# Reordering the last two experts of a streamed mixture-of-experts layer

### What does this kernel compute?

```python
x = layer_norm(DEEPNORM_ALPHA * x + h, ln1_g, ln1_b)
# top-4 experts per token, softmax gates
xb = ht_pad[tok]                       # the tokens of one expert
gu = xb @ w_gu[e] + b_gu[e]            # 1024 x 2048
gate = jnp.minimum(gu[:, :D_FF], SWIGLU_LIMIT)
up = jnp.clip(gu[:, D_FF:], -SWIGLU_LIMIT, SWIGLU_LIMIT)
act = (up + 1) * (gate * jax.nn.sigmoid(SWIGLU_ALPHA * gate))
ys = act @ w_down[e] + b_down[e]       # 1024 x 1024
# scaled by the gates and summed over the experts of each token
x = layer_norm(DEEPNORM_ALPHA * x + h, ln2_g, ln2_b)
```

### What was edited?

For the last pair (experts 30 and 31) the pieces are loaded, and the products done, in the order gate/up 30, gate/up 31, down 30, down 31. Expert 30's down pieces are loaded one by one. The activation and the gate matrices of this pair get room in ring pieces that are already used. The transposes of expert 31 stand in the middle of down 30, and the filling matmuls go. Expert 30 is combined by itself, with 64 rows of the contraction for each output half. Expert 31's down weights come in another layout (all rows of the first 512 output columns, then of the second); each output half is summed in two parts, even k in one half of the array's columns and odd k in the other, each half is copied to SBUF as 128 rows when it is done, and the combination adds the two parts by its contraction. The branch now stands between expert 30's combination and expert 31's down projection.

```diff
@@ unit: size of a load
-    if g < FIRST_ONES or e == NE - 1:
+    if g < FIRST_ONES or e == NE - 1 or (e == NE - 2 and j >= KD):
         size = 1
@@ rooms
+        act_of = {NE - 2: room(ENDING)[:, 0:512], NE - 1: room(ENDING)[:, 512:1024]}
+        spread_of = room(ENDING)[:, 1024:1536].rearrange("p (t i j) -> p t i j", t=NT, i=4)
+        spreadT_of = room(ENDING)[:, 1536:2048].rearrange("p (t h q) -> p t h q", t=NT, h=2)
+        ye_of = [room(ENDING + 1)[:, h * 512:(h + 1) * 512] for h in range(2)]
@@ SyncE
-            for e in range(HALVES // PER, NE):
-                for j in range(HALVES % PER if e == HALVES // PER else 0, PER):
+            order = [(e, j) for e in range(HALVES // PER, NE - 2) for j in range(PER)][HALVES % PER:]
+            order += [(e, j) for js in (range(KD), range(KD, PER)) for e in (NE - 2, NE - 1) for j in js]
+            for e, j in order:
@@ ScalarE
+            for h, ps in enumerate((down_ps, up_ps)):
+                act.wait_ge(last_down, h + 1)
+                act.activation(ye_of[h], ps[:, :], ACT.Copy).then_inc(last_rows, 1)
             root(NT)
             root(NT + 1)
@@ TensorE
-                elif ahead:
-                    keep_busy(turn_ps, 11)
+            def last_pair():
+                q, n = NE // 2 - 1, NE - 2
+                first, second = ring_spot(n), ring_spot(n + 1)
+                pe.wait_ge(xg_ready, 2 * q)
+                gate_up(0, n, first)
+                pe.wait_ge(spreadT_ready, q + 1)
+                pe.wait_ge(ye_ready, n + 1)
+                pe.wait_ge(ye2_ready, n + 1)
+                for t in range(NT):
+                    for half in range(2):
+                        combine(t, half, False)
+                turn_act(n)
+                open_gate_up(1, n + 1)
+                gate_up(1, n + 1, second)
+                def between():
+                    turn_act(n + 1)
+                    turn_spread(q, spread_of, 2)
+                down(n, 0, n, first, act_of[n], between)
+                pe.wait_ge(spreadT_ready, q + 2)
+                pe.wait_ge(ye_ready, n + 2)
+                pe.wait_ge(ye2_ready, n + 2)
+                for t in range(NT):
+                    for half in range(2):
+                        part = slice(CAP * half, CAP * half + CAP)
+                        pe.matmul(wide[:, 2 * t + half, :], spreadT_of[part, t, 0, :], ye[half][part, :],
+                                  start=False, stop=False, skip_group_check=True)
+            def last_half(h, part):
+                ps = (down_ps, up_ps)[h]
+                if part == 0:
+                    pe.matmul(ps[0:CAP, :], select(1, NE - 1), bias3[:, 2 * D + h * 512:2 * D + (h + 1) * 512],
+                              start=True, stop=False, skip_group_check=True)
+                w, got, count, freed = ring_spot(NE - 1)(KD + 2 * h + part)
+                pe.wait_ge(got, count)
+                for k in range(4 * part, 4 * part + 4):
+                    i = k % 2
+                    mm = pe.matmul(ps[CAP * i:CAP * i + CAP, :], act_of[NE - 1][:, k % 4, k // 4, :],
+                                   w[:, (k % 4) * 512:(k % 4 + 1) * 512], start=(k == 1), stop=(k >= KD - 2),
+                                   skip_group_check=True)
+                if part == 1:
+                    mm.then_inc(last_down, 1)
+            def last_combine(t, h):
+                pe.matmul(wide[:, 2 * t + h, :], spreadT_of[:, t, 1, :], ye_of[h], start=False, stop=True,
+                          skip_group_check=True).then_inc(moe_done, 1)
+            last_pair()
             with pe.If(over > CAP):
...
-            pe.wait_ge(ye_ready, NE + 1)
-            pe.wait_ge(ye2_ready, NE + 1)
+            pe.wait_ge(actT_ready, NE)
+            last_half(0, 0)
+            last_half(0, 1)
+            last_half(1, 0)
+            pe.wait_ge(last_rows, 1)
+            last_combine(0, 0)
+            last_half(1, 1)
+            last_combine(1, 0)
+            pe.wait_ge(last_rows, 2)
             for t in range(NT):
-                for half in range(2):
-                    combine(t, half, True).then_inc(moe_done, 1)
+                last_combine(t, 1)
@@ VectorE, end
             last_stats(0, 0)
+            last_stats(1, 0)
             last_stats(0, 1)
             variance(0)
-            last_stats(1, 0)
             last_stats(1, 1)
@@ laid_out
+    elif name == "w_last":
+        a = given["w_down"][0][NE - 1].reshape(KD, P, 2, 512).transpose(1, 2, 0, 3)
```

More of the change, by code:

```diff
@@ L90 @@
 NORM2 = NE * PER % HALVES
+ENDING = NORM2 + 1
 def home(name):
@@ L137, in landings, with build_layer @@
     return at
-def build_layer(nc, x, x_t, w_in, columns, b_v, sinks, b_gates, w_o_attn, w_pool_mix, w_o_pool, w_out, ln1_g, ln1_b,
+def build_layer(nc, x, x_t, w_last, w_in, columns, b_v, sinks, b_gates, w_o_attn, w_pool_mix, w_o_pool, w_out, ln1_g, ln1_b,
                 w_router, b_router, w_gu, biases, w_down, ln2_g, ln2_b, out):
@@ L214, in build_layer @@
         bias_raw = room(GATES, 2)[0:3 * NE, 0:3 * D]
+        act_of = {NE - 2: room(ENDING)[:, 0:512], NE - 1: room(ENDING)[:, 512:1024]}
+        act_of = {x: a.rearrange("p (f h j) -> p f h j", f=4, h=2) for x, a in act_of.items()}
+        spread_of = room(ENDING)[:, 1024:1536].rearrange("p (t i j) -> p t i j", t=NT, i=4)
+        spreadT_of = room(ENDING)[:, 1536:2048].rearrange("p (t h q) -> p t h q", t=NT, h=2)
+        ye_of = [room(ENDING + 1)[:, h * 512:(h + 1) * 512] for h in range(2)]
+        ending_free = (NE - 2) * PER + ENDING + 1 - half_of(NE - 2, 0)[0] + 1
         ln2_gain, ln2_shift = room(NORM2)[:, 0:D], room(NORM2)[:, D:2 * D]
@@ L334, in build_layer @@
         ye2_ready = sem("ye2_ready")
+        last_down = sem("last_down")
+        last_rows = sem("last_rows")
         moe_done = sem("moe_done")
@@ L439, in span @@
                 return src[:, i * HALF:(i + n) * HALF]
+            last_v = w_last.rearrange("p h k n -> p (h k n)")
             def load(e, j, n):
                 pos = half_of(e, j)[0]
-                sp.dma_start(room(pos, n), span(e, j, n)).then_inc(half_full[pos], 16)
+                src = last_v[:, (j - KD) * HALF:(j - KD + n) * HALF] if e == NE - 1 and j >= KD else span(e, j, n)
+                sp.dma_start(room(pos, n), src).then_inc(half_full[pos], 16)
             def take_over(pos):
@@ L496, in _ @@
             sp.dma_start(ln_g, ln1_g[0].partition_broadcast(P)).then_inc(ln1_in, 16)
-            for e in range(HALVES // PER, NE):
-                for j in range(HALVES % PER if e == HALVES // PER else 0, PER):
[L500 to L503, removed]
+            order = [(e, j) for e in range(HALVES // PER, NE - 2) for j in range(PER)][HALVES % PER:]
+            order += [(e, j) for js in (range(KD), range(KD, PER)) for e in (NE - 2, NE - 1) for j in js]
+            for e, j in order:
+                first, size = unit(e, j)
+                if j == first:
+                    sp.wait_ge(half_free, PER * e + j + size - HALVES)
+                    load(e, j, size)
             sp.wait_ge(half_free, NE * PER - HALVES + 1)
@@ L703, in pair @@
                 take_rows(2 * q + 1, 1)
-            for q in range(NE // 2):
-                pair(q, more=(q < NE // 2 - 1))
+            for q in range(NE // 2 - 1):
+                pair(q)
+            take_sigmoid(NE - 2)
+            take_sigmoid(NE - 1)
+            act.wait_ge(spread_turned, NE // 2)
+            act.activation(spreadT_of, gate_ps[:, :].rearrange("p (t h q) -> p t h q", t=NT, h=2),
+                           ACT.Copy).then_inc(spreadT_ready, 1)
+            take_rows(NE - 2, 0)
             act.wait_ge(flag_ready, 1)
@@ L709, in _ @@
             with act.If(over > CAP):
+                act.wait_ge(down_done, NE)
+                act.sem_inc(ye_ready, 1)
                 take_gathered(NE // 2)
@@ L1091, in turn_act, with turn_spread @@
                 mm.then_inc(act_turned, 1)
-            def turn_spread(q):
+            def turn_spread(q, spread=spread, step=1):
                 pe.wait_ge(spread_ready, q + 1)
@@ L1098, in turn_spread, with down @@
                         mm = pe.transpose(gate_ps[:, (2 * t + h) * P:(2 * t + h + 1) * P],
-                                          spread[:, t, h:h + 2, :].rearrange("p i j -> p (i j)"), ident[:, :])
+                                          spread[:, t, step * h:step * h + 2, :].rearrange("p i j -> p (i j)"),
+                                          ident[:, :])
                 mm.then_inc(spread_turned, 1)
-            def down(n, i, e, spot):
+            def down(n, i, e, spot, acts=actT, middle=None):
                 pe.wait_ge(ye_ready, n + 1)
@@ L1116, in down @@
                 for k in range(KD):
+                    if k == KD // 2 and middle is not None:
+                        middle()
                     w, got, count, freed = spot(KD + k // 2)
@@ L1121, in down @@
                         part = CAP * (half ^ i)
```

(58 more changed lines are left out.)

### What does the profiler show before the change?

The page is one execution under the profiler, slowest core; times in us unless marked ns, Lnnn a source line. Parts: engine busy times, 40 slices in busy tenths (PEclk is TensorE's granted clock), DMA queues, the critical chain, the costliest instruction groups (busy, mean ns, idle before and its releaser), DMA issues.

```text
span 1108.1 us, 11104 instructions
## 1 busy us (share of the span) xinstructions
PE 1053.1 (95%) x4897; PEld 506.2 (46%) x4897; DVE 318.7 (29%) x541; ACT 101.6 (9%) x167; POOL 5.0 (0%) x17
## 2 busy tenths in 40 slices
PE   9999999999999999999989989989999989999995
PEld 7845445354545454544333434443433333343442
DVE  3798887421212121212111212121111212111114
ACT  0021112110101010101000101010101000000101
POOL 1000000000000000000000000000000000000000
PEclk9999999999999999999999998999999999999998
DMA  9925797999999999999999999999999999999992
GB/s 296 416 102 205 292 421 283 350 430 428 427 432 434 428 432 429 431 431 429 431 431 428 430 434 434 426 429 432 434 428 428 431 435 431 428 426 434 429 415 116
DMA packets 28787, 437.84 MB, mean 395 GB/s; under 512 B 3616, under 2 KB 4192, under 8 KB 6624
## 3 DMA queue, kind: packets, MB, share of 16 engines
q1 hardware_dynamic: 28336, 436.86, 93.5%
q10 hardware_dynamic: 400, 0.23, 0.1%
HBM read 435.80 MB, written 1.05 MB: 394 GB/s over the span
## 4 chain that ended last, share of the span: by engine, by line
PE 56%; DMA 38%; DVE 3%; SPq 2%; issue 1%; ACT 0%; DVEq 0%
DMA arena<-in_w_gu_dram 36%; PE bank L1077 24%; PE bank L1122 11%; PE bank L837 8%; PE wide L1060 4%; PE bank L1052 3%; DMA arena<-in_w_in_dram 3%; PE bank L971 1%; PE bank L1090 1%; PE bank L1110 1%; SPq L427 0%; PE bank L1098 0%; PE bank L948 0%; DVE xs L1510 0%; PE wide L818 0%
## 5 line engine op out<-in xcount | busy, mean ns | idle before, releaser
L1077 PE MATMUL bank<-arena,feat 128*64 128x512 f32 x2048 | 470.2, 607 | 38.7 <-DMA arena<-in_w_gu_dram 38.0
L1077 PEld LDWEIGHTS bank<-arena,feat 128*64 128x64 f32 x2048 | 206.1, 140 | 285.8 <-issue 178.8
L1122 PE MATMUL bank<-arena,work 128*64 128x512 f32 x1024 | 226.8, 595 | 0.5
L1638 DVE TENSOR_SCALAR work<-bank 128x512 f32<-128x512 f32 x32 | 22.1, 692 | 417.3 <-PE bank L1077 417.3
L1122 PEld LDWEIGHTS bank<-arena,work 128*64 128x64 f32 x1024 | 70.7, 137 | 140.9 <-issue 127.9
L1670 DVE COPY feat<-bank 64x512 f32<-64x512 f32 x32 | 22.0, 689 | 236.7 <-PE bank L1110 236.7
L837 PE MATMUL bank<-arena,work 128*128 128x512 f32 x144 | 63.9, 593 | 0.0
L686 ACT ACTIVATE bank<-work 128x512 f32<-128x512 f32 x32 | 19.2, 601 | 477.5 <-DVE work L1638 477.5
L1060 PE MATMUL wide<-feat,work 128*128 128x512 f32 x128 | 59.2, 605 | 0.9 <-DVE feat L1670 0.9
L1052 PEld LDWEIGHTS bank<-work,xs 128*128 128x128 f32 x480 | 54.7, 192 | 9.4 <-issue 9.4
L1052 PE MATMUL bank<-work,xs 128*128 128x128 f32 x480 | 57.6, 278 | 0.0
(11 more groups left out here) (176 smaller groups left out, 482.2 us busy)
## 6 DMA issues: line engine op xcount, KB each, us to landing
arena<-in_w_gu_dram SPq DMA_DIRECT2D x44, 4096.0 KB, 44.1
arena<-in_w_down_dram SPq DMA_DIRECT2D x22, 4096.0 KB, 45.2
arena<-in_w_gu_dram SPq DMA_DIRECT2D x18, 2048.0 KB, 17.4
arena<-in_w_gu_dram SPq DMA_DIRECT2D x32, 1024.0 KB, 15.7
arena<-in_w_down_dram SPq DMA_DIRECT2D x9, 2048.0 KB, 16.2
arena<-in_w_down_dram SPq DMA_DIRECT2D x16, 1024.0 KB, 21.5
arena<-in_w_in_dram SPq DMA_DIRECT2D x14, 1024.0 KB, 24.3
arena<-in_w_gu_dram SPq DMA_DIRECT2D x4, 3072.0 KB, 44.8
```

Source lines behind the costliest of these rows:

```text
L1077: mm = pe.matmul(ps[half * CAP:(half + 1) * CAP, :], xg[:, k, i, :], w[:, col:col + 512], start=(k == 0 and j == 3), stop=(last and j < 3))
L1122: mm = pe.matmul(down_ps[part:part + CAP, :], actT[:, k % 4, k // 4, :], w[:, (k % 2) * D + half * 512:(k % 2) * D + (half + 1) * 512], st ...
L1638: dve.tensor_scalar(gate_c, gate_ps[:, :], SW_LIMIT, None, ALU.min).then_inc(gate_clamped, 1)
```

### How long did it take before?

| what | value |
|---|---|
| median of 3 runs | 1108.73 us (1106.83 to 1109.86) |
| profiled execution | 1109.89 us, span 1108.1 us |
| PE busy | 1053.1 us (95%) |
| DVE busy | 318.7 us (29%) |
| ACT busy | 101.6 us (9%) |
| DMA, mean over the span | 395 GB/s, 437.84 MB |
| mean granted TensorE clock | 0.985 of full speed |

### Did it help?

Change in run time: +0.56%.

The changed kernel took 1115.12 us (median of 4 runs, 1114.27 to 1115.72), against 1109.12 us for the kernel before (4 runs): a ratio of 1.0056, 95% interval 1.0043 to 1.0069. It is slower by 6 us, above the range that was given. A ratio is estimated from all runs of both kernels and can differ by some ten-thousandths from the quotient of two medians.

What follows compares the result with a forecast made beforehand. The prediction took TensorE, not the weight stream, to bound the kernel where the change acts. Removing 2.48 us of filling matmuls and adding 1.84 us for expert 30's combination gave -0.6 us, so 1108.1 us, range 1106.0 to 1110.8 us.

Steps and rivals of the forecast that it cites:

- No new wait for weights from the new load order: Second gate/up product of the last pair: its pieces arrive by about 1067 us, so TensorE meets no new wait.
- The filling matmuls, 2.48 us, leave the path: Where TensorE waited for the last SwiGLU: eleven filling matmuls go, 2.48 us less, with half a down projection there instead.
- The wait for the copies, about 0.9 us, stays: Copies out of the down bank and their wait, about 0.9 us: not removed, now following expert 30.
- The 64-row combination takes 1.84 us because the halves of the array overlap: Expert 30's own combination, contracting over 64 rows in alternating array halves: added, 1.84 us against 3.67 for a full one.
- The last down projection by output halves keeps its matmuls, hides one copy, and its own combination costs 3.67 us again: Expert 31's down projection: same matmuls, one copy hidden behind its second half, then a combination of 3.67 us.
- Sum -0.6 us: Whole path: 2.48 us of filling matmuls removed, 1.84 us of expert 30's combination added, net -0.6 us.
- The branch, now without a wait to hide behind, costs a microsecond or more: TensorE's overflow branch: a microsecond or more, counted only in the strongest way to the other side, not in the sum.
- the case against the forecast: 64-row matmuls do not overlap and the branch costs: 3.67 + 1 against 2.48, about 1111 us; further stall, about 1113 us.

### Why was the prediction wrong?

The prediction was 1108.1 us with a range of 1106.0 to 1110.8; the kernel took 1115.12 us.

**The main cause: the overflow branch of TensorE, never taken, had been hidden and was exposed.** In the kernel before it stood behind the sixteen matmuls of the last down projection and ahead of a wait of 0.87 us for a copy, and removing it there changed nothing (1109.56 us against 1108.59 us, ratio 1.0006, interval 0.9994 to 1.0018). The change put it behind that wait, with only a combination of 1.99 us between the two. TensorE then stands idle for 4.14 us (1085.95 to 1090.09), and the clock falls: the 24 records of down projection behind it take 7.54 us instead of 5.37 us. That is 4.14 + 2.17 = 6.3 us. With the branch and the register load for it removed and nothing else, the changed kernel took 1109.25 us instead of 1115.12 us, ratio to the kernel before 1.0001 (0.9989 to 1.0013), with a granted clock of 1.00 at the same place. The reverse also holds: putting the waits ahead of the branch in the old kernel made it 1116.88 us (ratio 1.0078), with an idle time of 4.44 us.

**What the branch costs.** With the DMA engines 2 to 3% busy it took 3.7 us behind the copy (old kernel with the waits first), and 3.95 us from the wait to the next matmul (changed kernel with the end of the weight stream cut). In the changed kernel, with the DMA engines 43% busy, the same stretch from the wait took 6.13 us, so by that one run the rest of the stream adds some 2.2 us.

That the time goes into fetching code is a reading of the queues, and no edit separates the fetch from the rest of the branch. The code comes as packets of 16 KB on a queue that the profile calls instruction; in the whole span the changed kernel moves 40 of them and without the branch 39, the kernel before 41 and without the branch 39. In each run with the branch one starts near that place. The rows are of a quarter of a microsecond each: changed kernel from 1087.50 us, changed kernel with the stream cut from 1082.50, old kernel with the waits first from 1095.75, old kernel from 1091.00 (queue and kind, packets, MB, share of 16 engines):

```profile
q8 instruction: 1, 0.02, 26.9%
q8 instruction: 1, 0.02, 36.3%
q8 instruction: 1, 0.02, 24.4%
q8 instruction: 1, 0.02, 23.0%
```

In the first three the next matmul comes 2.5, 2.9 and 2.5 us after the packet starts. In the old kernel the packet starts at 1091.06 us, 2.0 us before the down projection ends and 3.1 us before the combination, so the fetch had the time that it takes in the others before TensorE needed what stands behind the branch. By the two packets of the changed kernel, the stream did not lengthen the part behind the packet but the part ahead of it: from the wait to the packet it is 3.6 us in the changed kernel and 1.0 us with the stream cut. Why the packet starts so late there is open.

The Trainium skill, in "Runtime: NRT & Kernel Launch", section "Instruction fetch mechanics", says that code is refilled in blocks of 16 KiB and that a taken branch whose target is outside the window of two pages forces a fetch before execution goes on.
**Point by point.**

- "No new wait for weights from the new load order": right. The gate/up product of expert 31 ran in 13.73 us without a wait, against 13.95 us before.
- "The filling matmuls, 2.48 us, leave the path": right. They are absent, and the activation of expert 31 is ready before the first half of expert 30's down projection ends.
- "The wait for the copies, about 0.9 us, stays": right, 0.88 us.
- "The 64-row combination takes 1.84 us because the halves of the array overlap": nearly right, 1.99 us against 3.67 us for the same matmuls over 128 rows. The Trainium skill, "TensorEngine Tiling (Array Packing)", section "When to Use Tiling", has 2x row tiling for a contraction of at most 64; the trace comes near to it, with a factor of 3.67 / 1.99 = 1.84.
- "The last down projection by output halves keeps its matmuls, hides one copy, and its own combination costs 3.67 us again": right. Without the branch, down projection and last combination together took 11.4 us (1088.18 to 1099.57), against 11.3 us before (7.66 + 3.67).
- "Sum -0.6 us", the fill taken away and the small combination added: right for what it counted. From the start of the second half of gate/up 30 to the end of the span, both at full clock there in these two profiles, the changed kernel without the branch takes 1109.6 - 1051.17 = 58.4 us and the old one without it 1110.6 - 1051.33 = 59.3 us: -0.8 us. In the timed runs that is below what the interval shows.
- "The branch, now without a wait to hide behind, costs a microsecond or more", named only in the case against the forecast: this is the step that failed. The sum had no term for the branch, and the case against priced it at 1 us with no row behind the price; it cost 4.14 us of idle time. That case also had no term for the clock, which added 2.17 us. So the time given for it, 1111 us, was 4 us too low, even though it also counted 3.67 us for a combination that took 1.99; and it was made the unlikely case though the reordering itself put the branch behind the wait.

The old trace could not have given the price directly: only 0.87 us of idle time stood before the last combination, and that wait is the copy's. Such a row says that the branch is covered, not that it is cheap; its length does not appear while it is hidden.

### What carries over to other kernels?

In these kernels TensorE took 3.7 to 6.1 us to get past an untaken branch over a long body, and stood idle for what the work queued ahead did not cover. Put such a branch behind a long run of queued matmuls, ahead of the next wait, and better where the transfers have ended: with the branch ahead of the wait but behind fewer matmuls and amid transfers, part of the cost stayed (1111.0 us against 1109.25 without the branch). When a reordering moves a wait across a branch, price the branch by a row in which it is exposed, and add the clock: here an idle time of 2.0 to 4.4 us was followed by another 1.4 to 2.2 us in the matmuls behind it.

### What did the hardware show beyond that?

- Transfers of data delay the passing of a branch: in one run, cutting 4 MB off the end of the weight stream shortened the idle time at the branch from 4.14 to 1.96 us.
- Short idle times were enough for the lower clock: behind 1.96, 3.17 and 4.14 us the granted clock was 0.77, 0.76 and 0.69; behind 0.88 us, without the branch, it stayed at 1.00.
- Moving the branch in front of the wait, directly behind expert 30's down projection, hid only part of it (idle time 2.40 us, 1111.0 us, ratio 1.0017), though the kernel before hid all of it at the corresponding place, where the stream had ended and twice as many matmuls stood ahead. The code packet there started 0.3 us before the down projection ended, not 2.0 us.
- Twelve filling matmuls of 2.70 us ahead of the branch took only 0.97 us off the idle time, and the clock fell in spite of them: the 24 records took 7.07 us. Two code packets came at the branch instead of one; why the fill hid so little stays open.
